# Sharing the array's four quadrants between two chunks in a triangular inverse, with a new order of the work around it

### What is the reference?

```python
p = rms_norm(x, norm_mix_g) @ w_in                      # 512 frames, 1024 -> 3328 columns
# group A, 8 groups of 64 channels
u, b_gate, c_gate = split(p[:, :1536], 3)
y_conv = group_rms_norm(b_gate * causal_depthwise_conv(c_gate * u, conv_w), conv_norm_g, 8)
# group B, 8 heads of 64: token shift, then for each frame t, with a state of 64 x 64 per head
sa    = einsum("hvk,hk->hv", state, -kk_t)
state = state * w_t[:, None, :] + sa[..., None] * (kk_t * a_t)[:, None, :] + v_t[..., None] * k_t[:, None, :]
o_t   = einsum("hvk,hk->hv", state, r_t)
y_rwkv = (group_norm(o) + bonus) * g
x = x + concatenate([y_conv, y_rwkv]) @ w_out
h = rms_norm(x, norm_ffn_g)
x = x + moe(h)        # softmax router, top 4 of 32 experts, clamped SwiGLU, d_ff 1024
out = rms_norm(x, norm_final_g)
```

### What does the change do?

In `level_x` and `level_u` the loops over chunk and tile are exchanged, so that products of both chunks alternate, and the second chunk's products go to the opposite half of the partitions (`q ^ c`): its X lies with the two heads' halves exchanged, and its transposed U is written so too, with two transposes of 64 partitions in the place of one of 128. Around this, other things are moved: the identity is loaded with the other tables, and the transposes of x wait for all parameters; the first projection waits for all eight banks rather than one at a time; GpSimd clears the state, and does the first two convolution tiles ahead of the scan rather than one; the convolution's later pieces, sums and norms come at other steps; `wt` has other banks; and the second and later row tiles of the output projection are no longer interleaved with router transposes in the same way.

```diff
--- before.py
+++ after.py
@@ -192,7 +192,6 @@
             "bias_loaded", "g_final_loaded", "out_stored"))
         ld_w = [sem(f"w_in_loaded{b}") for b in range(4)]
         ld_late = sem("late_w_in_loaded")
-        ld_id = sem("identity_loaded")
         w_used = [sem(f"w_in_used{b}") for b in range(4)]
         full = [sem(f"bank_full{b}") for b in range(8)]
         free = [sem(f"bank_free{b}") for b in range(8)]
@@ -237,7 +236,7 @@
             fills[name] = (b, per_bank[b])
 
         LORA_AT, KK_AT, BONUS_AT = 2, 4, 7
-        CONV_SUMS = {(0, 0): 0, (1, 0): 1, (2, 0): 2, (3, 0): 3}
+        CONV_SUMS = {(0, 0): 0, (0, 2): 1, (2, 2): 2, (3, 2): 3}
         NLEV = len(LEVELS)
         for k in range(KD):
             plan(("hT", k), k)
@@ -305,12 +304,12 @@
                 if lev == 4:
                     plan2("tm_k", cp, 4)
             plan2("tm_b", cp, 4)
-            plan2("wt", cp, 0)
+            plan2("wt", cp, 4)
             plan(("u0", cp), 6)
             if cp > 0:
                 plan(("mean", cp - 1), 6)
-        X2_BANK = {(0, 0): 7, (0, 1): 0, (1, 0): 1, (1, 1): 7, (2, 0): 0, (2, 1): 1, (3, 0): 7, (3, 1): 0}
-        H2_BANK = {0: 2, 1: 4, 2: 2, 3: 4}
+        X2_BANK = {(0, 0): 7, (0, 1): 7, (1, 0): 0, (1, 1): 1, (2, 0): 7, (2, 1): 0, (3, 0): 1, (3, 1): 7}
+        H2_BANK = {0: 4, 1: 2, 2: 4, 3: 2}
         gn = last_cp - 1
         for name, b in ((("sa", NCH - 2), 2), (("o", NCH - 2), 3), (("st", NCH - 2), 2), (("var", gn), 6),
                         (("sa", NCH - 1), 2), (("g", gn), 4), (("o", NCH - 1), 3), (("spread", gn), 5),
@@ -341,6 +340,9 @@
             eng.wait_ge(full[b], n)
             return b
 
+        def half_of(q):
+            return slice(q * C, q * C + C)
+
         def first(n):
             return isinstance(n, int) and n == 0
 
@@ -355,9 +357,7 @@
             xv = x.rearrange("(a p) n -> p a n", p=P)
             for a in range(NT):
                 sp.dma_start(xa[:, a, :], xv[:, a, :]).then_inc(ld_x[a], 16)
-                if a == 0:
-                    sp.dma_start(mats[:, 0:1, :], consts[:, 0:1, :]).then_inc(ld_id, 16)
-            for dst, src in ((pc[:, :], pcol), (mats[:, 1:M_PACK, :], consts[:, 1:M_PACK, :]), (cm[:, :, :], masks), (iot[:, :], iota[:, 0:512]),
+            for dst, src in ((mats[:, 0:M_PACK, :], consts[:, 0:M_PACK, :]), (cm[:, :, :], masks), (pc[:, :], pcol), (iot[:, :], iota[:, 0:512]),
                              (wup[:, 0, :], wa_up), (wup[:, 1, :], g_up), (brt, b_router)):
                 sp.dma_start(dst, src).then_inc(ld_par, 16)
             for g in range(NGP):
@@ -495,12 +495,16 @@
                 pool.drain().then_inc(conv_done, 1)
 
             pool.wait_ge(ld_par, 112)
-            pool.wait_ge(p_ready, N_CONV0 + 3)
-            for piece in range(4):
-                conv_piece(piece)
+            for j in range(2):
+                pool.wait_ge(p_ready, N_CONV0 + 3 * (j + 1))
+                for piece in range(4):
+                    conv_piece(4 * j + piece)
+            pool.wait_ge(w_used[0], (NGP + 3) // 4)
+            pool.memset(state[0], 0.0)
+            pool.drain().then_inc(init_done, 1)
             pool.wait_ge(cm_ready, 1)
-            CONV_AT = {0: (4,), 1: (5,), 2: (6,), 3: (7,), 6: (8,), 7: (9, 10), 8: (11,), 12: (12,), 13: (13, 14), 14: (15,)}
-            NORM_AT = {4: 0, 9: 1, 15: 2, 18: 3}
+            CONV_AT = {7: (8,), 8: (9,), 9: (10,), 10: (11,), 13: (12,), 14: (13, 14), 15: (15,)}
+            NORM_AT = {3: 0, 5: 1, 16: 2}
             for cp in range(NCP):
                 for lev in range(NLEV):
                     if lev == 0:
@@ -519,6 +523,7 @@
                         conv_piece(n)
                     if step in NORM_AT:
                         conv_norm(NORM_AT[step])
+            conv_norm(NJ - 1)
 
             pool.wait_ge(ld_bias, 96)
             pool.drain()
@@ -758,8 +763,8 @@
             scan_gate_copy(last_cp)
             squares2(1)
             keep_rows(0)
+            squares2(2)
             keep_rows(1)
-            squares2(2)
             keep_rows(2)
             squares2(3)
             keep_rows(3)
@@ -936,9 +941,6 @@
             tt(pT[:, Q_R:Q_R + 4, :], pT[:, Q_R:Q_R + 4, :], dbuf, ALU.mult)
             nc.vector.tensor_copy(pend, dbuf.rearrange("p j (c t) -> p j c t", c=NCH)[:, :, :, C - 1])
             dve.drain().then_inc(cm_ready, 1)
-            dve.wait_ge(w_used[0], (NGP + 3) // 4)
-            nc.vector.memset(state[0], 0.0)
-            dve.drain().then_inc(init_done, 1)
 
             def cols3(t, cp):
                 return t[:, :, cp * P:(cp + 1) * P]
@@ -999,8 +1001,12 @@
 
             def transposed(cp, c):
 
-                nc.vector.transpose(TI[cp % 2][:, c, :, :].rearrange("p j t -> p (j t)"),
-                                    UI[cp % 2][:, c, :, :].rearrange("p j t -> p (j t)")).then_inc(t_ready[c], 1)
+                for q in range(c + 1):
+                    rows = half_of(q) if c else slice(0, P)
+                    to = half_of(1 - q) if c else slice(0, P)
+                    last = nc.vector.transpose(TI[cp % 2][to, c, :, :].rearrange("p j t -> p (j t)"),
+                                               UI[cp % 2][rows, c, :, :].rearrange("p j t -> p (j t)"))
+                last.then_inc(t_ready[c], 1)
 
             def first_inverse(cp):
 
@@ -1115,22 +1121,22 @@
             scan_gate(last_cp - 1)
             residual(1, 0)
             scan_centre(last_cp)
+            residual(1, 1)
             second_norm(0)
             scan_inverse(last_cp)
-            residual(1, 1)
+            second_norm(1)
             scan_unit(last_cp)
             scan_gate(last_cp)
+            residual(2, 0)
+            residual(2, 1)
             h2_gain(0)
-            residual(2, 0)
-            second_norm(1)
-            residual(2, 1)
             logits_bias(0)
-            h2_gain(1)
             second_norm(2)
             residual(3, 0)
+            h2_gain(1)
             logits_bias(1)
+            residual(3, 1)
             h2_gain(2)
-            residual(3, 1)
             logits_bias(2)
             second_norm(3)
             h2_gain(3)
@@ -1405,14 +1411,15 @@
         def _(pe):
             mm = nc.tensor.matmul
 
-            pe.wait_ge(ld_id, 16)
+            pe.wait_ge(ld_par, 112)
             for a in range(NT):
                 pe.wait_ge(h_ready, a + 1)
                 for k in range(KD):
                     last = nc.tensor.transpose(bank(k, a * P, (a + 1) * P), xa[:, a, k * P:(k + 1) * P], ident)
                     if a == NT - 1:
                         last.then_inc(full[fill(("hT", k))], 1)
-            pe.wait_ge(ld_par, 112)
+            for b in range(KD):
+                pe.wait_ge(free[b], 1)
 
             def head_sums(kind, j, src):
                 b = fill((kind, j))
@@ -1470,8 +1477,6 @@
                     b = fill(("p", i))
                     m0 = (i - g * GQ) * P
                     for k in range(KD):
-                        if i == 0:
-                            pe.wait_ge(free[k], 1)
                         last = mm(bank(b), wbuf[g % 4][:, k, m0:m0 + P], hT[:, k, :], start=(k == 0), stop=(k == KD - 1))
                     if i % GQ == GQ - 1:
                         pe.drain().then_inc(w_used[g % 4], 1)
@@ -1492,9 +1497,6 @@
             pe.wait_ge(cm_ready, 1)
             pe.wait_ge(init_done, 2)
 
-            def half_of(q):
-                return slice(q * C, q * C + C)
-
             def cell_out(b, q, j):
                 return psum[half_of(q), b * 512 + j * C:b * 512 + (j + 1) * C]
 
@@ -1521,23 +1523,27 @@
                 pe.wait_ge(lb_ready, cp * NLEV + lev + 1)
                 for c in range(2):
                     pe.wait_ge(u_ready[c], cp * (NLEV + 1) + lev + 1)
-                    b = fill((("X", lev), cp, c))
-                    for j in range(NJ):
+                b = [fill((("X", lev), cp, c)) for c in range(2)]
+                for j in range(NJ):
+                    for c in range(2):
                         for q in range(2):
-                            last = mm(cell_out(b, q, j), LB[(cp * NLEV + lev) % 2][half_of(q), c, j, :],
+                            last = mm(cell_out(b[c], q ^ c, j), LB[(cp * NLEV + lev) % 2][half_of(q), c, j, :],
                                       UI[cp % 2][half_of(q), c, j, :], start=True, stop=True)
-                    last.then_inc(full[b], 1)
+                        if j == NJ - 1:
+                            last.then_inc(full[b[c]], 1)
 
             def level_u(cp, lev):
                 for c in range(2):
                     pe.wait_ge(t_ready[c], cp * NLEV + lev + 1)
                     pe.wait_ge(x_ready[c], cp * NLEV + lev + 1)
-                    b = fill((("U", lev), cp, c))
-                    for j in range(NJ):
+                b = [fill((("U", lev), cp, c)) for c in range(2)]
+                for j in range(NJ):
+                    for c in range(2):
```

(25 more changed lines are left out.)

### What does the profiler show before the change?

How to read it: one execution, slowest core, us unless ns; L and a number is a source line. 1 busy time by engine, 2 the same in 40 slices (tenths; PEclk the granted TensorE clock), 3 DMA queues, 4 the chain that set the end, 5 groups by cost and what they waited for, 6 DMA issues and landing times.

```text
span 1502.6 us, 26554 instructions
## 1 busy us (share of the span) xinstructions
PE 1376.2 (92%) x9992; PEld 537.9 (36%) x9993; DVE 485.4 (32%) x1121; ACT 195.1 (13%) x353; POOL 271.0 (18%) x204
## 2 busy tenths in 40 slices
PE   7999999899859899999999989999989999999993
PEld 3444466675523233333233322232222232323320
DVE  2474144553563122323221322132222132322321
ACT  3412122221100000000000100010000010001012
POOL 0000634413310121112111121111121111111200
PEclk9999999999969999999999999999999999999996
DMA  8110000405389999999999999999999999999913
GB/s 337 56 67 18 1 3 4 170 4 183 154 343 393 387 397 416 415 414 412 415 409 405 416 406 413 414 416 413 415 406 415 414 417 413 412 388 397 388 39 124
DMA packets 75166, 454.80 MB, mean 303 GB/s; under 512 B 12686, under 2 KB 12942, under 8 KB 24192
## 3 DMA queue, kind: packets, MB, share of 16 engines
q1 hardware_dynamic: 63328, 432.90, 70.4%
q0 software_dynamic: 10624, 16.80, 4.7%
q10 hardware_dynamic: 1152, 4.19, 0.7%
HBM read 443.75 MB, written 16.84 MB: 307 GB/s over the span
## 4 chain that ended last, share of the span: by engine, by line
PE 74%; DMA 16%; issue 3%; DVE 3%; SPq 1%; ACT 1%; POOL 1%; POOLq 1%; DVEq 1%; ACTq 0%
PE psum L1848 21%; DMA weight_ring<-in_w_gu 13%; PE psum L1898 12%; PE psum L1475 9%; PE psum L1855 8%; PE psum L1906 4%; PE psum L1643 3%; PE psum L1485 3%; DMA work_area<-h_scratch,rows_to_gather 3%; DVE work_area L852 1%; PE psum L1527 1%; PE psum L1538 1%; PE psum L1508 1%; PE psum L1872 1%; PE psum L1833 1%
## 5 line engine op out<-in xcount | busy, mean ns | idle before, releaser
L1848 PE MATMUL psum<-weight_ring,work_area 128*64 128x512 f32 x2048 | 471.0, 604 | 39.0 <-DMA weight_ring<-in_w_gu 31.4
L1848 PEld LDWEIGHTS psum<-weight_ring,work_area 128*64 128x64 f32 x2048 | 138.5, 138 | 342.3 <-issue 278.2
L547 POOL DMA_INDIRECT sum_scratch<-work_area,rows_to_add x32 | 51.9, 1622 | 836.4 <-DVE conv_lagged L860 450.0
L856 DVE TENSOR_SCALAR work_area<-psum 128x512 f32<-128x512 f32 (+1 forms) x48 | 31.6, 685 | 521.4 <-PE psum L1872 265.4
L1475 PE MATMUL psum<-work_area,weight_ring 128*128 128x512 f32 x320 | 139.6, 594 | 2.5 <-issue 1.6
L1855 PE MATMUL psum<-weight_ring,work_area 128*32 128x512 f32 x1024 | 123.1, 598 | 0.0
L1898 PE MATMUL psum<-work_area 128*64 128x512 f32 x512 | 119.9, 605 | 0.0
L1898 PE MATMUL psum<-weight_ring,work_area 128*64 128x512 f32 x512 | 119.3, 603 | 0.0
L778 ACT ACTIVATE work_area<-psum 128x512 f32<-128x512 f32 x32 | 19.1, 597 | 635.9 <-PE psum L1872 329.3
L1475 PEld LDWEIGHTS psum<-work_area,weight_ring 128*128 128x128 f32 x320 | 60.1, 190 | 81.0 <-issue 81.0
L543 POOL DMA_INDIRECT work_area<-h_scratch,rows_to_gather x62 | 64.1, 1034 | 36.6 <-issue 18.6
(11 more groups left out here) (218 smaller groups left out, 1221.8 us busy)
## 6 DMA issues: line engine op xcount, KB each, us to landing
weight_ring<-in_w_gu SPq DMA_DIRECT2D x256, 1024.0 KB, 22.1
weight_ring<-in_w_down SPq DMA_DIRECT2D x64, 1024.0 KB, 22.0
work_area<-in_w_down SPq DMA_DIRECT2D x64, 1024.0 KB, 21.5
weight_ring<-in_w_in SPq DMA_DIRECT2D x13, 1024.0 KB, 8.8
work_area<-in_x SPq DMA_DIRECT2D x8, 512.0 KB, 10.6
weight_ring<-in_w_out SPq DMA_DIRECT2D x1, 4096.0 KB, 13.9
h_scratch<-work_area ACTq DMA_DIRECT2D x4, 512.0 KB, 5.3
sum_scratch<-work_area ACTq DMA_DIRECT2D x4, 512.0 KB, 7.4
```

Source lines behind the costliest of these rows:

```text
L547: pool.indirect_dma_start(dst, bass.IndirectOffsetOnAxis(ap=rows, axis=0), y, None, bounds_check=2 * T - 1, oob_is_err=False, compute_op=A ...
L856: return nc.vector.tensor_scalar(out, a, s1, None, op0)
L1848: last = mm(half(f, c), xi_a[:, k, :], wgu_sb[:, k, c0:c0 + 512], start=(k == 0), stop=False, skip_group_check=True)
```

### How fast was the old version?

| | |
|---|---|
| median of 3 runs | 1510.2 us (1504.51 to 1510.62) |
| the profiled execution | 1504.51 us, span 1502.6 us |
| TensorE busy | 1376.2 us (92%) |
| VectorE busy | 485.4 us (32%) |
| GpSimd busy | 271.0 us (18%) |
| ScalarE busy | 195.1 us (13%) |
| mean granted TensorE clock | 0.977 |
| chain that ended last | PE 74%, DMA 16%, issue 3%, DVE 3% |
| scan over the chunk pairs | about 171 to 355 us |
| first expert's first product (L1848) | 436.30 us |

### What happened to the run time?

Change in run time: +3.2%.

| | before | after |
|---|---|---|
| median | 1510.41 us (1504.51 to 1513.56, 4 runs) | 1558.49 us (1552.74 to 1562.17, 4 runs) |
| ratio to before | | 1.032, 95% interval 1.0275 to 1.0365 |
| span of the profiled execution | 1502.6 us | 1560.4 us |
| mean granted TensorE clock | 0.977 | 0.946 |
| first projection starts | 16.03 us | 20.73 us |

The kernel is 48.1 us slower, 3.2%. The whole loss stands ahead of the experts: they start 57.4 us later in the profiled executions, whose spans differ by 57.8 us. The profiled execution before is the fastest of its runs (1504.51 us) and the one after lies near the slowest (1562.08 us), so the traces show some 10 us more than the medians.

What follows compares the result with a forecast made beforehand. TensorE was taken to pace the scan, with projection pieces filling gaps. Terms -17 + 10.5 + 1.5 + 4 + 1 - 3 - 1.5 gave about -4.5 us, hence 1505.5 us, range 1492 to 1517.

Steps and rivals of the forecast that it cites:

- the work ahead of the experts counts one for one: Scan, its start and router tail stand wholly ahead of the experts' weight stream; time won or lost there moves the end equally.
- Four quadrants halve a level product, worth 17 us: Scan's inverse: sixteen products from 1.08 to 0.47 us (0.6 with tail); 0.5 us on 24 steps, 0.3 on 16, saves 17 us.
- GpSimd's second group ahead of the mask delays the scan by 10.5 us: Scan start: second convolution group, from near 171 us, takes 12 us before the first level mask; scan starts 10.5 us later.
- GpSimd's convolution no longer delays the masks at the third pair's end, 3 us: Stretch 280 to 300 us, 14.43 us of TensorE work at clock 0.91: masks no longer delayed by convolution, saves 3 us.
- The last norm behind the last level, 4 us: Before output projection: last convolution norm, a 1.71 us reciprocal and two GpSimd operations, follows the last level; costs about 4 us.
- The first projection starts 1 us later: Kernel start: first projection waits for all eight hT tiles, out at 16.97 us where it began at 16.03; costs 1 us.
- The reordered tail gives 1.5 us: Router tail, ahead of the experts: its new order saves 1.5 us.
- Lower clock, 1.5 us: Scan start: perhaps 1.5 us lost to a lower clock behind the idle time from GpSimd's late start.
- The strongest way to the other side: Scan: copy, add and transpose chain bounds level steps, half of 17 us comes; GpSimd start costs 13; about 1518; slower 0.25.

### Why was the prediction wrong?

The forecast was a small gain, 1505.5 us, range 1492 to 1517; the time was 1558.49 us, 48.1 us slower than before. That the work ahead of the experts counts one for one held between these two kernels: the experts' first product came 57.4 us later and the profiled span grew by 57.8 us.

**The main cause is the new order of the convolution.** With GpSimd's list, the places of the convolution's sums, reciprocals and norms, and the clear of the state put back, and all else of the change kept, the kernel took 1527.01 us: 31.5 us of the loss. With only the first half of it put back (second group inside the first pair, clear on VectorE) it took 1536.0 us, 22.5 us. Next come the banks of `wt`: with that one line put back it took 1541.85 us, 16.6 us. Then the tail: put back, 1545.65 us, 12.8 us. The level products on four quadrants are a gain: put alone on the kernel before they took 1499.46 us, 9.3 us less than before. The parts sum to 31.5 + 16.6 + 12.8 = 60.9 us and, by the traces, 4.7 us at the start, against 48.1 + 9.3 = 57.4 us to be explained. So they overlap, by some 8 us: the waits ahead of the `wt` products fall from 11.5 to 4.7 us already when the convolution's order alone is put back. Each part is a difference of two medians, and the runs of one kernel spread over 5 to 9 us, so the sizes are good to a few us. The convolution's order is the largest part beyond that spread; 16.6 and 12.8 us are not told apart.

Point by point:

1. *Four quadrants halve a level product, worth 17 us.* The mechanism was right, the size was not. Sixteen products fell from 1.08 to 0.63 us, which on 40 steps is 18 us, but 9.3 us came out. The term counted TensorE's time and took VectorE's extra transposes as hidden. In the trace with the products alone, VectorE has 3.71 us more to do in the first pair and TensorE 1.93 us less, and the pair is 0.8 us shorter; over the scan TensorE waits 2.6 us for VectorE in front of products that had no such wait before. That the transposes are the whole of the missing gain is not shown. The Trainium skill, TensorEngine Tiling (Array Packing), Theoretical Speedup, gives up to 2x for dimensions of 64 or less; by the trace it was 1.7x, for the products.
2. *GpSimd's second group ahead of the mask delays the scan by 10.5 us.* The direction was right and the step incomplete. The first level product came 18.0 us later, 4.7 of it from the start, so 13.3 us against 10.5. The prediction followed one edge, the convolution to the mask, and sized it well: with the clear of the state alone back on VectorE the delay was 10.2 us, counted from the projection's start. It missed that the clear of the state had moved behind the same convolution and that TensorE's very first products of the scan wait for it: 13.0 us idle until 188.20 us, and VectorE, ScalarE and GpSimd each once more behind that. This second wait cost 3.1 us there; in the time 6.0 us came back, which the spread of the runs does not make certain.
3. *The banks of `wt`.* The prediction had no term for them. But a bank also says whose read must come first. In its old banks the product needed nothing of VectorE's copy of `tm_b`; in the new ones it waited 11.5 us in four waits. In the first three of them the copy stands behind the next pair's first U and three transposes, and in the two longest (3.86 and 4.48 us) behind a convolution reciprocal of 1.75 us too. This was 16.6 us, from one line.
4. *GpSimd's convolution no longer delays the masks at the third pair's end, 3 us.* Wrong side. The step looked at GpSimd alone; VectorE's reciprocals of the same work had moved next to the pair's end, ahead of the copy for which `wt` now waits. From `wt` to `wt` the third pair took 44.2 us before and 51.1 us after. With the convolution's order put back it took 44.4 us, and with the banks of `wt` put back, the reciprocals where they were, 41.8 us: the time was lost only with both.
5. *The last norm behind the last level, 4 us.* Right: 4.6 us.
6. *The first projection starts 1 us later.* It started 4.7 us later. The banks' waits were in the sum; that the transposes of x now wait for the last small parameter load, which landed at 12.44 us where the transposes had begun at 9.91 us, was not. This part was read from the traces and not run by itself.
7. *The reordered tail gives 1.5 us.* It cost 12.8 us. The prediction named no wait that would go. On VectorE the last scan norm's reciprocal now stands behind the second addition of row 1 to x, which needs a product that ends at 417.7 us, and behind a norm of x that took 2.24 us where it took 0.75 us before (4.3 us of wait on TensorE), and each router product waits for VectorE with no projection between (4.9 us against 2.8 us). Nor did it see that both halves of row 0's projection now share a bank (2.3 us of wait, and 2.3 us by the slower run of the second half behind it).
8. *Lower clock, 1.5 us.* Too little. From the end of the 13.0 us wait to 200 us the granted clock was 0.60, and 0.50 (the level of 1.2 GHz) until 196 us; the 64 records of the first products took 1.99 us where they took 1.16 us at 1.00 before. The mean fell from 0.977 to 0.946, and TensorE was busy 9.3 us longer ahead of the experts although its level products were shorter. The Trainium skill, TensorE: Matmul & The Clock Gate, What's actually happening, states that the idle array is throttled and activity releases it; the trace agrees, with 0.60 behind the wait and 1.00 from 200 to 220 us. The idle time of such a wait is thus paid a second time in the work behind it. With the banks of `wt` put back, 11.5 us of waits went, and 16.6 us of time. It is not so for every wait: behind waits of 1.16 us ahead of `wt`, with the convolution's order put back, the clock stayed at 1.00.

The strongest way to the other side, as written, had the chain of copy, add and transpose and GpSimd's start as its causes and put 1518 us on them. That only half of the 17 us would come was close (9.3 us). Of the three costs it named one, GpSimd's late start, at 13 us; the convolution's order as a whole cost 31.5 us, and the banks and the tail were not in it.

### What carries over to other kernels?

In a kernel with hand-made semaphores, treat a change of bank, or of the engine that sets a semaphore, as an added edge: list who must have read the bank, and what stands ahead of that reader on its own engine, before calling the change free. When work moves ahead on an in-order engine, list every signal that the engine sends behind it, a small clear or the second half of a job on another engine included, and follow each to its first waiter. Where the matrix engine fills a dependency chain, a shorter product may bring only part of what it saves (9.3 of 18 us here), and a long new idle gap can cost its length and then a stretch at a lower clock.

### What did the runs show of the hardware?

A VectorE transpose of 64 partitions by 256 takes as long as one of 128 by 256 (by form, after, mean ns last):

```profile
L1007 DVE STREAM_TRANSPOSE weight_ring<-weight_ring 64x256 f32<-64x256 f32 x40 | 17.6, 440 | 0.9
...
L1007 DVE STREAM_TRANSPOSE weight_ring<-weight_ring 128x256 f32<-128x256 f32 x20 | 8.9, 445 | 2.7 <-issue 0.2
```

Splitting a transpose by halves of the partitions doubled its time: 20 more instructions, 11.1 us more on VectorE than the 15.4 us of before.

Two tensor-tensor operations of 128x512 float32 took 9.49 us in the tail, while GpSimd worked on 96x3072 tiles; such a pair took 1.47 us elsewhere:

```profile
426.95 6.26 POOL L533 TENSOR_TENSOR weight_ring<-weight_ring,work_area 96x3072 f32<-96x3072 f32 x1
427.42 9.49 DVE L857 TENSOR_TENSOR work_area<-work_area 128x512 f32<-128x512 f32 x2
```

The kernel before has the same 9.48 us, so this pair explains no difference. That the two engines hinder each other is suggested by the times alone; no run here separates them.
